# State-space input tables made late into the weight ring, lags from one small product set, and a two-place rotation for the last two expert rounds of the first layer

**Profiler page.** One profiled execution on the slowest core, in us unless ns is written; L12 is line 12 of the kernel. 1 busy time (PEld: TensorE's weight loads), 2 busy tenths in 40 slices (PEclk: granted clock), 3 DMA queues, 4 the chain that ended last, 5 costly groups with the idle time before them and its releaser, 6 DMA issues.

```text
span 682.3 us, 13366 instructions
## 1 busy us (share of the span) xinstructions
PE 597.6 (88%) x5547; PEld 398.0 (58%) x5547; DVE 230.5 (34%) x528; ACT 139.4 (20%) x313; POOL 189.6 (28%) x226
## 2 busy tenths in 40 slices
PE   8999999999999988979698879999998489749683
PEld 6888787887566655656264644447564257426331
DVE  4234325165241123102132897678203004102013
ACT  3111223242121111111113221024221103102013
POOL 1000030161899997790780000031000000000001
PEclk9999999999996989779789998999999789969798
DMA  9996997897989999999999996997899999999994
GB/s 304 342 356 118 334 332 215 288 409 232 407 357 386 412 423 419 419 423 420 420 396 395 385 349 272 416 427 291 329 425 423 422 423 423 419 422 425 393 391 122
DMA packets 91380, 248.41 MB, mean 364 GB/s; under 512 B 28580, under 2 KB 61636, under 8 KB 68276
## 3 DMA queue, kind: packets, MB, share of 16 engines
q1 hardware_dynamic: 90036, 242.68, 93.2%
q0 software_dynamic: 880, 4.26, 1.5%
q10 hardware_dynamic: 400, 0.57, 0.3%
HBM read 242.29 MB, written 5.20 MB: 363 GB/s over the span
## 4 chain that ended last, share of the span: by engine, by line
PE 66%; DMA 17%; DVE 7%; POOL 3%; ACT 2%; SPq 2%; issue 2%; DVEq 0%; POOLq 0%; ACTq 0%
DMA ring<-in_moe_w_up 13%; PE ps L2319 13%; PE ps L2009 8%; PE ps L2668 7%; PE ps L2156 6%; PE ps L2359 5%; PE ps L2012 4%; PE ps L2069 4%; DMA ring<-in_moe_w_down 4%; PE ps L2410 3%; PE ps L2152 2%; PE ps L2220 2%; PE ps L2209 1%; SPq L596 1%; PE ps L2108 1%
## 5 line engine op out<-in xcount | busy, mean ns | idle before, releaser
L2319 PE MATMUL ps<-ring,xg 128*32 128x256 f32 x1536 | 109.9, 411 | 26.4 <-DMA ring<-in_moe_w_up 26.2
L2319 PEld LDWEIGHTS ps<-ring,xg 128*32 128x32 f32 x1536 | 58.2, 118 | 68.4 <-issue 43.1
L2359 PE MATMUL ps<-ring,hidT 128*32 128x512 f32 x440 | 59.4, 638 | 12.0 <-DMA ring<-in_moe_w_down 8.8
L1657 DVE SCALAR_TENSOR_TENSOR y_split<-ps,gslot,y_split 128x512 fp32r<-128x512 f32 x30 | 21.2, 747 | 124.4 <-ACT y_split L1226 117.8
L2009 PE MATMUL ps<-xnT,ring 128*128 128x256 f32 x256 | 57.7, 381 | 1.0 <-ACT xnT L1083 1.0
L1652 DVE TENSOR_TENSOR hid<-sg,ps 128x256 f32<-128x256 f32 (+1 forms) x18 | 7.2, 399 | 137.2 <-ACT sg L1198 126.0
L2009 PEld LDWEIGHTS ps<-xnT,ring 128*128 128x128 f32 x256 | 47.8, 190 | 8.6 <-ACT xnT L1083 1.2
L1037 POOL TENSOR_TENSOR xh<-x,normw 128x1024 f32<-128x1024 f32 x1 | 2.4, 2372 | 168.8 <-DVE x L1647 168.8
L2156 PE MATMUL ps<-pick,xn 128*128 128x256 f32 x192 | 44.0, 382 | 0.0
L2410 PE MATMUL ps<-y_split,pickT 128*128 128x512 f32 x120 | 35.2, 435 | 9.2 <-issue 5.5
L2359 PEld LDWEIGHTS ps<-ring,hidT 128*32 128x32 f32 x440 | 15.3, 117 | 41.6 <-issue 36.4
(11 more groups left out here) (423 smaller groups left out, 1003.9 us busy)
## 6 DMA issues: line engine op xcount, KB each, us to landing
ring<-in_moe_w_up SPq DMA_DIRECT2D x56, 1024.0 KB, 16.4
ring<-in_moe_w_down SPq DMA_DIRECT2D x51, 1024.0 KB, 15.8
ring<-in_moe_w_gate SPq DMA_DIRECT2D x38, 1024.0 KB, 13.2
ring<-in_attn_w_qkv SPq DMA_DIRECT2D x10, 1024.0 KB, 11.8
ahead_gu<-in_moe_w_gate SPq DMA_DIRECT2D x8, 1024.0 KB, 15.9
ring<-in_ssm_w_out SPq DMA_DIRECT2D x16, 512.0 KB, 8.6
ahead_gu_next<-in_moe_w_gate SPq DMA_DIRECT2D x7, 1024.0 KB, 23.6
ring<-in_moe_w_gate SPq DMA_DIRECT2D x10, 512.0 KB, 7.5
```

The source lines that it names most:

```text
L1657: return V.scalar_tensor_tensor(out=y_split[:, 1, cols], in0=ps[:, DNB + half, :], scalar=p.gslot[:, r:r + 1], in1=y_split[:, 0, cols], op ...
L2319: ins = mm(ps[CAP * h:CAP * (h + 1), GUB, F * half:F * (half + 1)], p.xg[:, c, CAP * (ROUND * r + h):CAP * (ROUND * r + h + 1)], w, start= ...
L2359: ins = mm(ps[CAP * h:CAP * (h + 1), DNB + b, :], hidT[:, r, j, CAP * h:CAP * (h + 1)], w, start=(j == 0), stop=(j == FT - 1), tile_positi ...
```

**Starting point.**

| what | value |
|---|---|
| time, median of 3 runs (lowest to highest) | 682.83 us (680.75 to 688.81) |
| span of the profiled execution | 682.3 us |
| TensorE busy | 597.6 us, 88% of the span |
| GpSimd busy | 189.6 us, 28% |
| chain that ended last | TensorE 66%, DMA 17%, VectorE 7%, GpSimd 3% |
| DMA | 248.41 MB, mean 364 GB/s |

**Computes.**

```python
bbar_re = f_re * br - f_im * bi
bbar_im = f_re * bi + f_im * br
bu_re = jnp.einsum('blgc,gpc->blgp', u, bbar_re)
bu_im = jnp.einsum('blgc,gpc->blgp', u, bbar_im)
...
_, _, x_re, x_im = lax.associative_scan(_complex_affine_combine, (a_re, a_im, bu_re, bu_im), axis=1)
y = (jnp.einsum('blgp,gcp->blgc', x_re, c_re.astype(jnp.float32))
     - jnp.einsum('blgp,gcp->blgc', x_im, c_im.astype(jnp.float32)))
y = y.reshape(bsz, s, D_MODEL) + d_skip.astype(jnp.float32) * h32
...
for e in range(N_EXPERTS):
    hid = jax.nn.silu(t @ w_gate[e]) * (t @ w_up[e])
    out = out + gates[:, e:e + 1] * (hid @ w_down[e]).astype(jnp.float32)
```

**Modification.** The four input pieces are made into the third place of the ring's slots (one into another buffer), transposed, and kept there. GpSimd makes one piece after the lags are stored and three after the down product of round 5. The lags come from one set of 64 products on zero-padded pairs of the inputs' map, are stored in eight transfers, and are loaded back from memory as before. Rounds 6 and 7 use the first two places of each slot in turn. The output weights of the mixer and the first weights of the second layer are assigned to other places, with their load order changed to match.

```diff
+        def place_of(layer, turn, kind):
+
+            if layer is None:
+                return (0, 1, 0)[kind]
+            if layer or turn < HELD_FROM:
+                return kind
+            return ((0, 1, 0), (1, 0, 1))[turn - HELD_FROM][kind]
+
+        def place(s, at):
+
+            return ring[:, s, MAT * at:MAT * (at + 1)]
+
+        def unturned(i):
+
+            return (place(i, 2) if i < BLK - 1 else xnT[:].rearrange("p k t -> p (k t)")).rearrange(
+                "p (s r m c) -> p s r m c", s=JP, r=2, m=Q)
+
+        def turned(i):
+
+            return place(i, 2).rearrange("p (b n) -> p b n", b=4) if i < BLK - 1 else stage[:]
+
+        PIECES = (BLK - 1, *range(BLK - 1))
...
+                def load_held():
+
+                    six, seven = HELD_FROM, HELD_FROM + 1
+                    experts = [expert_at(six, s) for s in range(RING)]
+                    sp.wait_ge(S.first_done, six)
+                    for s in range(RING):
+                        gate_up(0, experts[s], s, 0, slot_full[s], to=place_of(0, six, 0))
+                    sp.wait_ge(S.gu_done, six)
+                    for s in range(RING):
+                        gate_up(0, experts[s], s, 1, second_full[s], to=place_of(0, six, 1))
+                    later = [expert_at(seven, s) for s in range(RING)]
+                    sp.wait_ge(S.first_done, six + 1)
+                    for s in range(RING):
+                        down(0, experts[s], s, down_full[s], to=place_of(0, six, 2))
+                    sp.wait_ge(S.gu_done, six + 1)
+                    for s in range(RING):
+                        gate_up(0, later[s], s, 0, slot_full[s], to=place_of(0, seven, 0))
+                    sp.wait_ge(S.down_done, six + 1)
+                    for s in range(RING):
+                        gate_up(0, later[s], s, 1, second_full[s], to=place_of(0, seven, 1))
+                    sp.wait_ge(main.gath_done, 4 * NO)
+                    sp.dma_start(normw_b[:], norms[2].rearrange("(b o c) -> b o c", b=BLK, o=1).to_broadcast([BLK, 32, 2 * P]))\
+                      .then_inc(small_loaded, 16)
+                    sp.wait_ge(S.first_done, seven + 1)
+                    down_in_quarters(0, later, place_of(0, seven, 2))
...
-            sp.wait_ge(tab_evac, 8)
-            sp.wait_ge(lags_stored, 16 * 2)
-            sp.dma_start(lag_dram[ZROWS:], lags).then_inc(lags_stored, 16)
+
+            def place_lags(s):
+
+                src = bass.AP(tensor=lag_dram.tensor, offset=2 * s * GC * D, ap=[[D, P], [GC * D, 2], [1, D]])
+                sp.dma_start(place(s, 0).rearrange("p (l n) -> p l n", l=2), src).then_inc(toe_loaded, 16)
+
+            sp.wait_ge(lags_stored, 16 * (2 + Q))
             sp.wait_ge(main.gu_done, 2 * NO)
-            sp.wait_ge(wb_stored, 48)
-            sp.dma_start(ring[:, 2, 0:4096], wb_dram[:, 0:2, :].rearrange("p i n -> p (i n)")).then_inc(wb_loaded, 16)
-            sp.dma_start(ring[:, 3, 0:2048], wb_dram[:, 2, :]).then_inc(wb_loaded, 16)
-
-            def place_lags(s):
-
-                src = bass.AP(tensor=lag_dram.tensor, offset=2 * s * GC * D, ap=[[D, P], [GC * D, 2], [1, D]])
-                sp.dma_start(ring[:, s, GU:SLOT].rearrange("p (l n) -> p l n", l=2), src).then_inc(toe_loaded, 16)
-
-            sp.wait_ge(lags_stored, 16 * 3)
-            sp.wait_ge(main.down_done, 2 * NO + 2)
             for s in range(RING):
                 place_lags(s)
 
@@ -720,6 +768,7 @@
                         sp.dma_start(out_weights(s, half)[:, :, h * WCOL:(h + 1) * WCOL],
                                      wout[:, half:KT:2, h * D + s * WCOL:h * D + (s + 1) * WCOL]).then_inc(slot_full[s], 16)
 
+            sp.wait_ge(main.down_done, 2 * NO + 2)
...
+            def load_skip():
+
+                for q in range(2 * BLK):
+                    src = bass.AP(tensor=a["ssm_d"].tensor, offset=2 * JP * GC * (q // 2) + GC * (q % 2),
+                                  ap=[[0, GC], [2 * GC, JP], [1, GC]])
+                    pool.dma_start(dsk[GC * q:GC * (q + 1)], src).then_inc(raw_loaded, 16)
...
             def chunk_inputs(i):
 
+                into = unturned(i)
                 mine = slice(8 * i, 8 * (i + 1))
                 t = tmp[:].rearrange("p (s m c) -> p s m c", s=8, c=GC)
                 br, bi = (bbar[:, r, mine].unsqueeze(2).to_broadcast([P, 8, Q, GC]) for r in range(2))
                 ar, ai = (apw[:, r, 0:Q, mine].rearrange("p l s -> p s l").unsqueeze(3).to_broadcast([P, 8, Q, GC])
                           for r in range(2))
-                pc(G_.tensor_tensor(wbt[:, :, 0], br, ar, ALU.mult))
+                pc(G_.tensor_tensor(into[:, :, 0], br, ar, ALU.mult))
                 pc(G_.tensor_tensor(t, bi, ai, ALU.mult))
-                pc(G_.tensor_tensor(wbt[:, :, 0], wbt[:, :, 0], t, ALU.subtract))
-                pc(G_.tensor_tensor(wbt[:, :, 1], br, ai, ALU.mult))
+                pc(G_.tensor_tensor(into[:, :, 0], into[:, :, 0], t, ALU.subtract))
+                pc(G_.tensor_tensor(into[:, :, 1], br, ai, ALU.mult))
                 pc(G_.tensor_tensor(t, bi, ar, ALU.mult))
-                pool.wait_ge(raw_loaded, 16 * (1 + i))
-                pc(G_.tensor_tensor(dsk[:].rearrange("p j a c -> p (j a) c"), dsk[:].rearrange("p j a c -> p (j a) c"),
-                                    ident[:, 0:GC].unsqueeze(1).to_broadcast([P, GJ, GC]), ALU.mult))
-                G_.tensor_tensor(wbt[:, :, 1], wbt[:, :, 1], t, ALU.add).then_inc(tab_ready, 1)
-                pool.wait_ge(tab_ready, i + 1)
-
-            def store_inputs(i):
-
-                pool.wait_ge(tab_evac, 2 * (i + 1))
-                load_skip(i + 1)
-                pool.dma_start(wb_dram[:, i, :], turned[:].rearrange("p b n -> p (b n)")).then_inc(wb_stored, 16)
+                G_.tensor_tensor(into[:, :, 1], into[:, :, 1], t, ALU.add).then_inc(tab_ready, 1)
+                pool.wait_ge(tab_ready, WC + PIECES.index(i) + 1)
...
-            pool.wait_ge(main.first_done, 2)
-            chunk_inputs(0)
-            chunk_outputs((0, 1))
-            store_inputs(0)
-            chunk_inputs(1)
-            chunk_outputs((2,))
+            chunk_outputs((0, 3, 1, 2))
             steps()
-            tables((1, 2, 4, 8))
-            store_inputs(1)
-            chunk_inputs(2)
-            tables((16,))
-            store_inputs(2)
-            chunk_inputs(3)
-            pool.wait_ge(wb_stored, 48)
-            chunk_outputs((3,))
+            tables((1, 2, 4, 8, 16))
+            pool.wait_ge(lags_stored, 16 * (2 + Q))
+            chunk_inputs(PIECES[0])
+            pool.wait_ge(main.down_done, HELD_FROM)
+            for i in PIECES[1:]:
+                chunk_inputs(i)
...
+            def take_lags():
+                act.wait_ge(lags_done, LAGS_DONE)
+                nc.scalar.copy(lags[:, :, JP // 2:, :].rearrange("p l s c -> p s l c"),
+                               ps[:, HTB, :].rearrange("p (s l c) -> p s l c", l=Q, c=GC)).then_inc(lags_taken, 1)
+                act.wait_ge(lags_ready, 1)
+                for l in range(Q):
+                    act.dma_start(bass.AP(tensor=lag_dram.tensor, offset=(ZROWS + GC * l) * D, ap=[[JP * GC, 2 * BLK], [D, GC], [1, JP * GC]]),
+                                  lags[:, l].rearrange("p s c -> p (s c)")).then_inc(lags_stored, 16)
...
+            def pair_inputs():
+
+                dve.wait_ge(main.first_done, 2)
+                for g2 in range(2):
+                    part = slice(NS * g2, NS * (g2 + 1))
+                    V.memset(paired[part, :, :, 1 - g2, :], 0.0)
+                    ins = V.tensor_copy(paired[part, :, :, g2, :], bbar[part])
+                ins.then_inc(paired_ready, 1)
...
+            def turn_chunk_inputs(n):
+
+                pe.wait_ge(tab_ready, WC + n)
+                pe.wait_ge(tab_evac, TAKEN + 2 * (n - 1))
+                piece = unturned(PIECES[n - 1])
                 for st in range(JP):
                     for r in range(2):
-                        for par_g, bank in enumerate(banks):
-                            rows = slice(NS * par_g, NS * (par_g + 1))
-                            ins = mm(ps[:, bank, GC * st:GC * (st + 1)], wbt[rows, st, r].rearrange("p m c -> p (m c)"),
-                                     wC[rows, 0, r, JP * i + st, :], start=(r == 0), stop=(r == 1), tile_position=(NS * par_g, 0))
-                return ins
+                        ins = nc.tensor.transpose(ps[:, st // 2, (2 * (st % 2) + r) * P:(2 * (st % 2) + r + 1) * P],
+                                                  piece[:, st, r].rearrange("p m c -> p (m c)"), ident)
+                ins.then_inc(tab_turned, 1)
+
+            def lag_products():
+
+                pe.wait_ge(paired_ready, 1)
+                pe.wait_ge(wc_ready, WC)
+                for i in range(JP):
+                    bank = (GUB, HTB)[i // 4]
+                    for r in range(2):
+                        for b in range(BLK):
```

(177 more changed lines are left out.)

53 lines of the change are left out of this document (18 added, 35 removed).

**Predicted.** Transfers and GpSimd's last table were taken to bound rounds 5 to 7; down product near 308, three pieces to about 348, then 3.4, 1.3, 3.8 and 3.6 us to near 360, some 3 us earlier: 679.5 us, range 673 to 686.

**Outcome.** Slower: a run takes 3.8% more time than it did.

The kernel takes 710.88 us in the median of 4 runs (707.59 to 711.88), against 681.79 us before (median of 4 runs); the ratio is 1.0375, with a 95% interval of 1.0327 to 1.0422. The profiled execution spans 709.7 us, 27.4 us more than the 682.3 us before.

What follows compares the result with a forecast made beforehand.

Steps and rivals of the forecast that it cites:

- The transfers and GpSimd's last table bound rounds 5 to 7: First layer, rounds 5 to 7: nearly gapless transfers at about 420 GB/s and GpSimd's last input table, 328.45 to 342.44, bound them.
- Two stores of 1 MB less are 5 us, less 1 to 2 us for lag stores in small pieces, so round 5's down product ends near 308: Ahead of round 6: two table stores removed at 2.5 us each, less lag stores; down product ends near 308, not 311.3.
- The term of 1 to 2 us: Before round 6: the cost of lag stores in small pieces, some 1 to 2 us, set against the removed table stores.
- Three pieces of 13.3 us in a row from there: After round 5's down product: GpSimd makes three pieces in a row, about 13.3 us each, to about 348.
- About 12 us from the last piece to the end of the up product: Round 7: transposes 3.4 us, evacuation about 1.3, combine and warm-up 3.8, up product 3.6, ending near 360.
- Two places keep the transfers' queue filled: Rounds 6 and 7: with two places instead of three, 4 MB lands in about 10 us against 3.7 us of product.
- The shift passes on to the end: After round 7: the shift of some 3 us earlier passes through the mixer into the second layer.
- The way to the other side: Rotation runs the queue dry at two or three hand-overs, or GpSimd's pieces start later: some 8 us lost, at 688.
- The gain that was forecast: Whole kernel: 679.5 us, round 7's up product some 3 us earlier; chance of within 1% 0.62, faster by over 1% 0.25.

**Why the prediction was wrong.**

The prediction was 679.5 us, from 673 to 686, as a small gain; the kernel takes 710.88 us. The main cause is the way the lags are stored. ScalarE issues them as eight transfers of 512-byte pieces; it stands 17.0 us at those issues, and the last store lands 32.8 us after its issue, at 325.0 us, with GpSimd's first input piece waiting for it. With the same 512 KB in one transfer of 4 KB per partition the kernel took 681.76 us: 29 us less. The lags' values then lie at other addresses; the rest of the program and the bytes that it moves are the same. That run changed the number of transfers and the size of their pieces together, and which of the two held ScalarE at its issues is open.

Times in us at the marks of the chain, each an end or a start from the traces:

| | before | changed kernel | lags in their own buffer | same, GpSimd issues the stores | one lag transfer |
|---|---|---|---|---|---|
| ScalarE begins to evacuate round 4 | 284.6 | 297.0 | 300.9 | 281.1 | 280.7 |
| down product of round 5 ends | 311.3 | 319.4 | 322.6 | 309.8 | 309.3 |
| three late pieces begin | | 338.3 | 322.7 | 310.0 | 309.5 |
| up product of round 7 ends | 362.9 | 392.5 | 374.9 | 360.7 | 360.2 |
| kernel, median | 681.8 (684.5 in the 13 runs taken with the three on the right) | 710.9 | 695.1 | 678.7 | 681.8 |

The prediction, step by step:

- **The transfers and GpSimd's last table bound rounds 5 to 7.** Right once the stores are out of the way. With the lags in a buffer of their own and GpSimd issuing their stores, the rest of the change being whole, the chain runs through the three late pieces and the transfers stand at 419 to 421 GB/s.
- **Two stores of 1 MB less are 5 us, less 1 to 2 us for lag stores in small pieces, so round 5's down product ends near 308.** This is the step that failed. I priced the lag stores by their bytes and left out who issues them and who waits for them. The term of 1 to 2 us measured 29 us in the kernel's time. It has two parts, taken off one after the other: the buffer shared with the first piece (a buffer of its own gave 710.88 to 695.11 us), and ScalarE held at the issues (with GpSimd issuing instead, 695.11 to 678.67 us, of which a part is that the lags were ready 5 us earlier). Round 5's down product ended at 319.4; without the stores' cost it ended at 309.3 to 309.8, so even then the gain was 1.5 to 2.0 us and not 3. Why it was not 3 is open.
- **Three pieces of 13.3 us in a row from there.** Right in size: 338.29 to 378.00 is 39.7 us. The start was wrong: near 308 was forecast and 338.29 measured, since the piece ahead of them, which I took as done by then, began at 325.08.
- **About 12 us from the last piece to the end of the up product.** From the first transpose it was 14.3 us in the changed kernel (378.24 to 392.54) and 10.7 us with GpSimd issuing (349.98 to 360.70). The transposes alone took 3.66 us against 1.95: TensorE's granted clock was 0.50 from 378 to 382 us in the one, its lower level of 1.2 GHz, after 5.3 us idle, and 1.00 from 349.9 to 357.0 us in the other, its upper level of 2.4 GHz, after 1.4 us idle. The forecast took over 3.4 us from the kernel before, where the clock in that stretch was 0.55.
- **Two places keep the transfers' queue filled.** Right where the products come in time, 419 to 421 GB/s. In the changed kernel the transfers fell to 203 GB/s from 325 to 350 us: the products that free the places came late, TensorE alone waiting 11.95 us for the first piece.
- **The shift passes on to the end.** Right: 29.7 us at round 7's up product, 27.4 us in the span.
- **The way to the other side** that the prediction named, GpSimd's pieces starting later, is the one that happened, with the kernel 31.4 us above the forecast in place of some 8. The late store behind it was not named.

The gain that was forecast is in the change all the same: with the stores issued by GpSimd from a buffer of their own it takes 678.67 us, 0.9899 of the 13 runs of before taken with it. That the up product of round 7 then ends at 360.7, near the 360 that was forecast, is in part luck: round 5's down product ended 1.8 us later than forecast, and the stretch behind the last piece was 1.3 us shorter.

**What to carry to other kernels.**

Before a store is priced by its bytes, ask three things of it: how many packets it makes and beside which queue, which engine stands at its issues and what that engine owes to others, and who waits for it to land because its source is reused. Here 0.5 MB out of 242 MB cost 29 us, and the page's DMA shares hid it, because the stores' queue took 0.6% of the transfer engines' time while the weights' queue kept them busy. A buffer shared between a store's source and the next producer turns a late landing into a wait on the chain.

**What the hardware showed that was not expected.**

ScalarE's queue of small packets was slow beside SyncE's queue of large ones. In the changed kernel, from 286 to 290 us (queue, packets, MB, share of 16 engines; q1 carries SyncE's weights and q10 ScalarE's stores):

```profile
q1 hardware_dynamic: 230, 1.64, 97.2%
q10 hardware_dynamic: 110, 0.05, 4.4%
```

ScalarE's queue moved 110 packets in 4 us while SyncE's moved 230, which are about fourteen times as large (1.64 MB / 230 = 7.1 KB against 0.5 KB). At that rate the 1088 packets that it moved from 270 to 330 us take 40 us, and the stores were under way from 279.8 to 325.0. With the lags in one transfer, from 282 to 286 us:

```profile
q1 hardware_dynamic: 149, 1.08, 65.0%
q10 hardware_dynamic: 138, 0.52, 31.5%
```

The same queue beside the same neighbour moved about as many packets in 4 us, 138 against 110, but they carried ten times the bytes, and nearly the whole table was through. With the lags in a buffer of their own, from 310 to 314 us, the weights' queue ran low:

```profile
q1 hardware_dynamic: 90, 0.71, 52.6%
q10 hardware_dynamic: 398, 0.19, 16.0%
```

ScalarE's queue then moved 398 packets in 4 us. So in the changed kernel it was held by its neighbour and not by the size of its packets alone. The Trainium skill, page "DMA: Bandwidth & Descriptors", section "Queues, rings and completion order", states that each transfer engine goes round the queues that have work for it, a packet at a time. A packet there is a group of descriptors, typically 9 to 17, and need not be what the profile counts as one. The trace fits a sharing by turns and not by bytes: 110 small packets beside 230, 138 large ones beside 149, where the bytes stand at 0.05 to 1.64 MB and 0.52 to 1.08 MB.

The same eight transfers from GpSimd became 384 packets of 0.53 MB in all, and landed 6.1 to 9.2 us after issue, while all transfers together ran at 395 to 422 GB/s. So eight transfers do not by themselves land late. Why the two queues cut them differently was not tried.

ScalarE's issues were not equal: of the eight, the first took 1.18 us, the next four 0.6 to 0.9 us, and the last three 3.7 to 4.6 us. That a queue's room ran out there is likely, but only argued.
